# Fourier mixing of a linear-attention block: products for 257 of 512 frequencies, the rest from sums and differences, and another table of fill points

**Trace summary.** One profiled execution on the slowest core, in us unless ns is written; L12 is line 12 of the kernel. 1 busy time (PEld: TensorE's weight loads), 2 busy tenths in 40 slices (PEclk: granted clock), 3 DMA queues, 4 the chain that ended last, 5 costly groups with the idle time before them and its releaser, 6 DMA issues. The chain is left out here.

```text
span 3571.8 us, 41511 instructions
## 1 busy us (share of the span) xinstructions
PE 3328.9 (93%) x17728; PEld 2693.0 (75%) x17728; DVE 1396.3 (39%) x1953; ACT 1226.7 (34%) x1849; POOL 1.2 (0%) x6
## 2 busy tenths in 40 slices
PE   6986999999999899999998998999999989899998
PEld 5764887777877678777787865788888777578876
DVE  2753344343332634334333246531214345442233
ACT  3414454222234545422225225531113243242222
POOL 0000000000000000000000000000000000000000
PEclk9998999999999999999999999999999989999999
DMA  3221224764232023366522400322223322033322
GB/s 118 71 66 47 84 94 109 187 167 140 87 117 71 20 77 105 95 177 171 160 89 71 91 34 1 107 67 64 60 71 134 108 68 96 1 95 96 103 97 77
DMA packets 416824, 329.56 MB, mean 92 GB/s; under 512 B 23417, under 2 KB 357817, under 8 KB 416385
## 3 DMA queue, kind: packets, MB, share of 16 engines
q1 hardware_dynamic: 400640, 317.74, 29.7%
q10 hardware_dynamic: 16000, 9.18, 1.1%
HBM read 324.74 MB, written 2.15 MB: 92 GB/s over the span
## 5 line engine op out<-in xcount | busy, mean ns | idle before, releaser
L287 DVE TENSOR_TENSOR w_lo<-raw,w_hi 128x1024 fp32r<-128x1024 f32 (+1 forms) x494 | 570.1, 1196 | 969.8 <-ACT w_hi L275 969.5
L275 ACT CAST w_hi<-raw 128x1024 fp32r<-128x1024 f32 (+1 forms) x494 | 483.6, 1030 | 767.5 <-PE ps L330 579.1
L328 PE MATMUL ps<-hT_hi,w_hi 128*128 128x512 f32 (+2 forms) x1616 | 575.1, 356 | 10.7 <-DVE hT_lo L704 7.5
L329 PE MATMUL ps<-hT_lo,w_hi 128*128 128x512 f32 (+2 forms) x1616 | 567.3, 351 | 0.0
L330 PE MATMUL ps<-hT_hi,w_lo 128*128 128x512 f32 (+2 forms) x1616 | 566.9, 351 | 0.0
L328 PE MATMUL ps<-xT_hi,w_hi 128*128 128x512 f32 x1024 | 424.5, 415 | 46.2 <-DVE arena L753 27.3
L329 PE MATMUL ps<-xT_lo,w_hi 128*128 128x512 f32 x1024 | 404.1, 395 | 0.0
L330 PE MATMUL ps<-xT_hi,w_lo 128*128 128x512 f32 x1024 | 402.3, 393 | 0.0
L328 PE MATMUL ps<-w_hi,hT_hi 128*128 128x512 f32 x904 | 362.6, 401 | 28.4 <-DVE hT_lo L1205 13.9
L329 PE MATMUL ps<-w_lo,hT_hi 128*128 128x512 f32 x904 | 356.3, 394 | 0.0
L330 PE MATMUL ps<-w_hi,hT_lo 128*128 128x512 f32 x904 | 355.9, 394 | 0.0
(11 more groups left out here) (336 smaller groups left out, 3637.2 us busy)
## 6 DMA issues: line engine op xcount, KB each, us to landing
scratch_sb<-in_ada_w SPq DMA_DIRECT2D x96, 512.0 KB, 4.1
raw<-in_ffn_w_in SPq DMA_DIRECT2D x88, 512.0 KB, 6.4
raw<-in_ffn_w_down SPq DMA_DIRECT2D x30, 1024.0 KB, 5.0
raw<-in_ffn_w_gate SPq DMA_DIRECT2D x44, 512.0 KB, 4.0
raw<-in_ffn_w_up SPq DMA_DIRECT2D x44, 512.0 KB, 5.3
raw<-in_ffn_w_out SPq DMA_DIRECT2D x20, 1024.0 KB, 5.0
raw<-in_ev_w_in SPq DMA_DIRECT2D x16, 1024.0 KB, 5.3
raw<-in_xa_w_kv SPq DMA_DIRECT2D x16, 1024.0 KB, 5.5
```

The lines of the kernel that those rows point to most:

```text
L275: act.copy(self.split_chunk(c)[0][:, half], self.raw_chunk(c)[:, half]).then_inc(self.split_hi, 1)
L287: ins = dve.tensor_tensor(lo[:, half], self.raw_chunk(c)[:, half], hi[:, half].bitcast(F32), ALU.subtract)
L328: pe.matmul(out, w[0], x[0], start=first, stop=False)
L329: pe.matmul(out, w[0], x[1], start=False, stop=False)
```

**Timings so far.**

| | before |
|---|---|
| time, median of 3 runs | 3571.46 us (3570.5 to 3572.21) |
| time of the profiled execution | 3573.61 us |
| its span | 3571.8 us |
| TensorE (PE) busy | 3328.9 us, 93% |
| VectorE (DVE) busy | 1396.3 us, 39% |
| ScalarE (ACT) busy | 1226.7 us, 34% |
| DMA, mean rate | 92 GB/s |
| products over time, line 2772 | 64 matmul instructions, 32.4 us busy, from 3051.7 us to 3108.8 us |

**Reference program.**

```python
def fourier_mix(f):
    B, T, _ = f.shape
    fg = f.reshape(B, T, FN_GROUPS, FN_GROUP_CH).astype(jnp.float32)
    out = jnp.fft.fft2(fg, axes=(1, 3), norm='ortho').real
    return out.reshape(B, T, FN_WIDTH).astype(f.dtype)
```

```python
def gla_chunked(q, k, v, log_a, s0):
    ...
    s_prev, s_fin = _gla_scan(kv, decay, s0)
    ...
    att = jnp.einsum('bhnld,bhnmd->bhnlm', qe, kc * jnp.exp(-b)) * lower
    o = jnp.einsum('bhnlm,bhnme->bhnle', att, vc) + jnp.einsum('bhnld,bhnde->bhnle', qe, s_prev)
```

**Change tried.** The cosine table is symmetric over the 512 frequencies and the sine table antisymmetric. The products over time are made for columns 0 to 256 alone. The cosine product over channels gives 257 columns and the sine product 255 columns (1 to 255), in separate parts of one bank. ScalarE copies columns 0 to 256 to the result; VectorE then writes columns 257 to 511, in descending order, as the even part minus the odd part, and adds the odd part to columns 1 to 255 in place. The bank of a channel step is free when both are done. The table of fill points has other numbers, and VectorE now has fill points of its own for these additions.

```diff
     half = SEQ // 2
...
+    s_group, s_out, s_pair, s_lo = stage_sems(
+        k, "dft", "pe:dft_group", "act:dft_out", "dve:dft_pair", "dve:dft_lo",
+        counts={"dft_group": n, "dft_out": n + 1, "dft_pair": 8, "dft_lo": 1})
     bank = lambda x: k.ps[:, banks[x % 2], :]
+    free = lambda x: s_out(x + 1) if steps[x][0] == "time" else s_pair(2 * steps[x][1] + 2)
...
             if x >= 2:
-                pe.wait_ge(*s_out(x - 1))
+                pe.wait_ge(*free(x - 2))
...
-                    ins = pe.matmul(bank(x), ft[:, t, g * P:(g + 1) * P], time[i % 2][:, t, :], start=t == 0,
-                                    stop=t == TX - 1)
+                    ins = pe.matmul(bank(x)[:, 0:half + 1], ft[:, t, g * P:(g + 1) * P], time[i % 2][:, t, 0:half + 1],
+                                    start=t == 0, stop=t == TX - 1)
...
-                pe.matmul(bank(x), chan[:, 0:P], gg[:, 2 * i % 4], start=True, stop=False)
+                pe.matmul(bank(x)[:, 0:half + 1], chan[:, 0:P], gg[:, 2 * i % 4, 0:half + 1], start=True, stop=True)
                 yield x + 0.5
-                pe.matmul(bank(x), chan[:, P:2 * P], gg[:, (2 * i + 1) % 4], start=False, stop=True).then_inc(*s_group.up(1))
+                pe.matmul(bank(x)[:, half + 1:], chan[:, P:2 * P], gg[:, (2 * i + 1) % 4, 1:half], start=True,
+                          stop=True).then_inc(*s_group.up(1))
...
-            act.copy(gg[:, i % 4] if over == "time" else y[:, i], bank(x)).then_inc(*s_out.up(1))
+            dst = gg[:, i % 4] if over == "time" else y[:, i]
+            act.copy(dst[:, 0:half + 1], bank(x)[:, 0:half + 1]).then_inc(*s_out.up(1))
         yield n
-        act.wait_ge(*s_out(n))
+        act.wait_ge(*s_pair(8))
         act.copy(part[0], y).then_inc(*s_out.up(1))
 
-    def low_parts(dve):
+    def pairs(dve):
+        for x, (over, i) in enumerate(steps):
+            if over == "channels":
+                yield x + 1 - 1e-6
+                first, odd = y[:, i, 1:half], bank(x)[:, half + 1:]
+                dve.wait_ge(*s_out(x + 1))
+                dve.tensor_tensor(ap(y[:, i], SEQ - 1, [[-1, half - 1]]), first, odd, ALU.subtract).then_inc(*s_pair.up(1))
+                dve.wait_ge(*s_pair(2 * i + 1))
+                dve.tensor_tensor(first, first, odd, ALU.add).then_inc(*s_pair.up(1))
         yield n
         dve.wait_ge(*s_out(n + 1))
         dve.tensor_tensor(part[1], y, part[0].bitcast(F32), ALU.subtract).then_inc(*s_lo.up(1))
...
-GLA_FILL = {"first": 1.75, "turned_0": 2.25, "turned_1": 2.75, "scores_0": 4.0, "masks_0": 6.0, "out_0": 6.75,
-            "turned_2": 7.25, "turned_3": 8.0, "scores_1": 10.5, "masks_1": 12.0}
+GLA_FILL = {"first": 2.0, "turned_0": 3.0, "turned_1": 4.0, "scores_0": 4.0, "masks_0": 6.0, "out_0": 6.0,
+            "turned_2": 7.0, "turned_3": 8.0, "scores_1": 10.0, "masks_1": 12.0}
...
             run(pair, 0)
+            if pair:
+                fill("dve", "turned_3")
             run(pair, 1)
             mask(pair, 0)
             mask(pair, 1)
+            fill("dve", f"masks_{pair}")
```

More of the change, by code:

```diff
@@ L2749, in fourier @@
 def fourier(k, y, part, tab, chan, gg, ft, lane, banks):
+    half = SEQ // 2
     time = [tab[:, i * TX * SEQ:(i + 1) * TX * SEQ].rearrange("p (t n) -> p t n", t=TX) for i in range(2)]
@@ L2758, in fourier @@
     done = {step: x + 1 for x, step in enumerate(steps)}
-    s_group, s_out, s_lo = stage_sems(k, "dft", "pe:dft_group", "act:dft_out", "dve:dft_lo",
-                                      counts={"dft_group": n, "dft_out": n + 1, "dft_lo": 1})
+    s_group, s_out, s_pair, s_lo = stage_sems(
+        k, "dft", "pe:dft_group", "act:dft_out", "dve:dft_pair", "dve:dft_lo",
+        counts={"dft_group": n, "dft_out": n + 1, "dft_pair": 8, "dft_lo": 1})
     bank = lambda x: k.ps[:, banks[x % 2], :]
+    free = lambda x: s_out(x + 1) if steps[x][0] == "time" else s_pair(2 * steps[x][1] + 2)
     def multiply(pe):
@@ L2801, in over @@
         for x in (n - 2, n - 1):
-            k.bank_free[banks[x % 2]] = s_out(x + 1)
-    place(k, lane, n, multiply, take_out, low_parts, over)
+            k.bank_free[banks[x % 2]] = free(x)
+    place(k, lane, n, multiply, take_out, pairs, over)
     return part, s_lo(1)
```

**After the run.** The edit hardly moved the run time (-0.19%).

| | before | with the change |
|---|---|---|
| time, median of 20 runs each | 3572.18 us (3569.15 to 3576.57) | 3565.67 us (3562.96 to 3571.06) |
| ratio to before, 95% interval | | 0.9981 (0.9974 to 0.9988) |
| profiled execution / its span | 3573.61 / 3571.8 us | 3564.85 / 3562.9 us |
| first Fourier product to first product of the head norm | 72.9 us | 65.8 us |

What follows compares the result with a forecast made beforehand. TensorE was taken to set the pace nearly everywhere in the stretch. The GLA ending 12 us earlier, less about 2 us for a low clock, was put at net about 10.5 us, giving 3561 us, range 3556.5 to 3566.

Steps and rivals of the forecast that it cites:

- 0.2% line: Whole kernel's time: faster by over 0.2% was given a chance of 0.8, within 0.2% 0.17, slower 0.03.
- TensorE sets the pace in the stretch, and half the columns take half the time: Fourier products, 3051.7 to 3121 us: about 37 us of TensorE, all on the chain of waits; about 18 us go.
- VectorE's additions lie where it has slack: VectorE, shared stretch: eight added additions of 255 columns, some 3 us, fall in places where it has slack.
- The recurrence is not shortened, and the fill that the new table takes away leaves waits: TensorE idles about 4.2 us before the first scores; ScalarE's two copies show, about 1.3 us, before the next transposes.
- The stretch gets 12 us shorter before the clock is counted: Following the chain of waits through, the linear attention (GLA) ends 12 us earlier, its last scores start 11.6 us earlier.
- The new low clock costs about 2 us: First scores: the new 4.2 us wait lowers the granted clock behind it, as a 2.65 us wait did; about 2 us.
- Behind the stretch nothing waits for DMA: Behind the GLA, nothing waits for DMA (3 GB/s there), so the net gain of about 10.5 us stays.
- The way to the other side, a clock low over most of the stretch, 3575 us: Shared stretch: waits at four points keep the clock low, halved products cost as before, waits add: 3575 us; slower 0.03.

**Why the prediction was right in its direction and range, and too high in its gain.**

The main cause of the measured 6.5 us is that the Fourier products over time and channels have half the columns. With that alone, under the fill table of before, the kernel took 3560.0 us (12.7 us less than the kernel before on that chip), and the stretch in which the Fourier branch and the linear attention share TensorE fell from 72.9 to 61.6 us. The new fill table took 4.3 us of that back (65.8 us), and alone, with whole products, it made the kernel slower: 3575.6 us, ratio 1.0012 (1.0003 to 1.0022). The forecast was a gain of about 10.5 us. The measured 3565.67 us lies 0.3 us inside the upper end of its range (3556.5 to 3566). The gain of 0.19% falls just on the side of the 0.2% line that was given a chance of 0.17, not on the one given 0.8, though its interval, 0.12 to 0.26%, covers both: that the range held owes something to luck.

The words for what follows: TensorE transposes the keys of the attention four times, forward and backward for each of two pairs of heads, and makes the state products from each. VectorE then runs its recurrence over the chunks on them. For each pair TensorE then makes the scores and mixes them with the values. The third transposes and the third and fourth state products belong to the second pair. A wait was filled, in some runs, with products of a constant whose result is unused. The granted clock is the share of TensorE's full clock, 1.00 at 2.4 GHz and 0.50 at 1.2 GHz.

- **TensorE sets the pace in the stretch, and half the columns take half the time.** Right at the same clock. An instruction of 257 columns took 0.216 us on the chain of waits (1.73/8), one of 512 columns 0.43 us (3.43/8); the 80 instructions are worth 17 us by that, where about 18 us of chain were forecast. TensorE's busy time in the stretch fell by 13.1 us only (64.8 to 51.7 us), as more of it was at the low clock. The Trainium skill (FP8 and Floating Point Precision, "TensorE Precision Notes") says that a true fp32 product makes 4 passes through the array. The trace agrees: two instructions at 0.216 us are 0.43 us, and 4 times 257 columns at 2.4 GHz are 0.43 us.
- **VectorE's additions lie where it has slack.** Right: 0.41 and 0.42 us a pair, 3.3 us in all, and none of them stands on the chain of waits in the stretch.
- **The recurrence is not shortened, and the fill that the new table takes away leaves waits.** Right, in size too: 4.38 us ahead of the first scores (forecast 4.2), 1.26 us ahead of the third transposes (forecast 1.3).
- **The stretch gets 12 us shorter before the clock is counted.** Nearly right: 11.0 us, compared as nearly like for like as the runs allow. With unused products in the longest wait alone, the stretch was 61.9 us, and a low clock stood behind the wait of 2.65 us only, as in the kernel before. With unused products in all three waits it was 60.8 us, 12.1 us below before, and the kernel took 3559.9 us. But there the granted clock behind the wait of 2.65 us was 1.00 too, while the kernel before had paid for a low one: sixteen Fourier instructions took it 8.69 us, and 7.13 us in the run with the new table alone, where the clock was full.
- **The new low clock costs about 2 us.** This is the step that failed, as a term that was mis-sized. The forecast counted one new low stretch, behind the wait of 4.2 us, and priced it rightly: the first mixing product came 26.2 us after the start of the stretch, and 24.1 us with that wait filled, so it cost 2.1 us. There was a second, behind the wait of 1.26 us that was forecast too, but without a price: by the third state products another 1.7 us were lost. Together the new ones cost 3.9 us (65.8 against 61.9 us). The third, behind the wait of 2.65 us, cost 1.1 us more (61.9 against 60.8 us), but was there before. The three windows had granted clocks of 0.50, 0.59 and 0.59; the first scores took 3.78 instead of 2.06 us, the third transposes 1.51 instead of 0.88 and the eight instructions behind them 2.94 instead of 1.90, and the fourth state products 2.67 instead of 1.53 us. So 11.0 less 3.9 us are the 7.0 us measured in the stretch, where the forecast had 12 less 2, which is 10 and not the 10.5 us that it went by.
- **The low stretches are not independent.** With only the longest wait filled by unused products, the transposes and products behind the next wait, which still lasted 1.27 us, ran at the full clock as well (0.84 and 1.90 us). So the wait of 1.26 us was not enough by itself for the slow transposes. Nor was it enough that a long one stood ahead of it: with the new table and whole products, a wait of 1.26 us came some 18 us behind one of 4.38 us with slow scores, and the transposes took 0.85 us at a granted clock of 1.00. In the changed kernel it came some 15 us behind, in both of its traces. What decides between them stays open.
- **Behind the stretch nothing waits for DMA.** Wrong as a statement, though it cost nothing: in every trace, the one of before too, the output weights are waited for there, 7.2 to 7.5 us, and 9.2 us in the first trace of the changed kernel. Its second trace had 7.4 us. The wait was there before, so it did not change the sum.
- **The way to the other side, a clock low over most of the stretch, 3575 us.** It did not come: the mean granted clock of the stretch was 0.86, against 0.95 before. But it pointed at the right mechanism.

Of the clock the Trainium skill (TensorE: Matmul & The Clock Gate, "What's actually happening") says that "the default state is throttled, and activity releases the throttle", with 1.2 GHz as the idle and 2.4 GHz as the busy state. The trace agrees: the eight instructions that take 1.73 us at a granted clock of 1.00 take 2.73 us where it is 0.59 over the window, and busy work without any use keeps it at 1.00. The same page's section "HAM oscillation — how this bites in real kernels" tells of a kernel whose TensorE waits for DMA between short pieces of work and is throttled again at each piece. The three low stretches here look alike, behind waits for VectorE and ScalarE of 4.38, 1.26 and 2.65 us, but not every wait has one behind it: one of 1.78 us in the same kernel had none.

Why the new fill table cost time is seen by comparing the two kernels with halved products from the start of the stretch on. The new table puts eight fp32 products (16 instructions) ahead of the first transposes and four behind them, instead of seven and two, so the first state products came at 7.7 instead of 6.5 us. It keeps none for the wait ahead of the first scores: these started at 19.5 instead of 18.3 us, and at the low clock, so mixing started at 26.2 instead of 23.0 us. It keeps none for ScalarE's copies either, and the third state products came at 38.4 instead of 32.6 us. Part of that was given back later, where the old table too leaves waits with a low clock behind them (a wait of 3.08 us, then 2.83 us for the fourth state products). How much of the 4.3 us is placement and how much the clock was not shown, as no run filled the waits that the old table leaves; with its own waits filled, the new table came to 60.8 us, 0.8 us below the old one with its waits unfilled.

**What to carry to other kernels.**

When filler work gets shorter, the waits that it used to cover are uncovered. Of the two tables tried here, the better one keeps more filler behind the instruction that starts the other engine's chain, and less in front of it; one laid out anew for the short products was not tried. An unfilled wait of TensorE can cost twice: once for itself, and once for the products behind it at half the clock. Here the second price was 3.9 us of an 11 us gain. Price it at every wait that is left, not at the longest alone, and test it by filling the wait with unused products. When a stretch is compared, measure it from its own first instruction: the same code ahead of it moved by 6 us between traces.

**What the runs showed of the hardware that was not expected.**

- A wait of 1.26 us had a low clock behind it (0.59, transposes 1.51 us) when a wait of 4.38 us stood some 15 us earlier, and none (transposes 0.84 us) when that earlier wait was filled. With whole products under the new table it had none either (transposes 0.85 us), some 18 us behind an unfilled wait of 4.38 us. Waits of 1.78 and 1.79 us had none.
- 70 instructions of unused work made the kernel 5.8 us faster than the changed one by medians (3559.9 against 3565.7 us, beside 3572.7 and 3572.2 us for the kernel before), 5.0 us by the stretch.
- A wait for a DMA of the output weights varied from 7.4 to 9.2 us between two executions of the same kernel.
